# Hybrid diffusion trunk on one core: adaLN modulation section 1 summed on VectorE, with unit columns adding the partitions

## The edit

Section 1 is no longer multiplied on TensorE. In four places during the projections VectorE waits for a slot of section 1 and, for each of its two rows and each of the two conditions, multiplies 128 x 2048 weights by a per-partition number and adds them to a sum in SBUF (`sum_slot`). After the first half of the projection mo, TensorE adds the 128 partitions of both sums with a stationary operand that has one column of ones (`section_sums`); the transposes of section 1 follow the second half of mo. Section 2 takes the three places where section 1's slots were multiplied, and its own former places are empty. The sums lie in `pT1` and in the joined `mkT` and `mqT`. A ring slot of section 1 becomes free when VectorE has summed it. The number of weight loads, their order and their size stay as they were. The diff, without the declarations of semaphores:

```diff
...
         cT = sb("cT", [P, KD * NB + 30])
+        unit = sb("unit", [P, NB, 32])
         cols = sb("cols", [P, DEPTH, ROWS_L])
...
             og = sb("og", [P, NB, ML], where=mixer)
-            mkT = sb("mkT", [P, NB, MH, P], where=mixer)
-            mqT = sb("mqT", [P, NB, MH, P], where=mixer)
+            turned_heads = sb("turned_heads", [P, 2 * NB * MH * P], where=mixer)
             qT = sb("qT", [P, NB, 4, P], where=mixer)
             kT0 = sb("kT0", [P, NKV, P], where=mixer)
...
             pT1 = sb("pT1", [P, 4, 2, 2, P], where=mixer)
             W = sb("W", [P, 2, MH, NB, P], where=mixer)
+        mkT, mqT = (turned_heads[:, i * NB * MH * P:(i + 1) * NB * MH * P].rearrange("p (b h t) -> p b h t", b=NB, h=MH)
+                    for i in range(2))
         sq = work[:, 0:KD * TOK].rearrange("p (k t) -> p k t", k=KD)
...
             shid = sb("shid", [P, KF, SLOTS], where=experts)
+        sums = [pT1.ap().rearrange("p i j k t -> p (i j k t)"), turned_heads.ap()]
         xtok = ring[:, 5, 0:NB * D].rearrange("p (b d) -> p b d", b=NB)
...
                     if i < SEC_SLOTS - 1:
-                        sp.wait_ge(mod_read, (SEC_SLOTS - 1) * (SECTIONS * ml + ms) + i + 1)
+                        if ms == 1:
+                            sp.wait_ge(slot_summed, SEC_SLOTS * ml + i + 1)
+                        else:
+                            sp.wait_ge(mod_read, (SEC_SLOTS - 1) * ((SECTIONS - 1) * ml + ms // 2) + i + 1)
                     else:
...
 
+            def section_sums(l, s):
+
+                bank = begin(("modrow", l, s))
+                pe.wait_ge(slot_summed, SEC_SLOTS * (l + 1))
+                for b in range(NB):
+                    for g in range(4):
+                        mm = pe.matmul(bank[32 * g:32 * g + 32, :], unit[:, b, :], sums[b][:, g * WB:(g + 1) * WB],
+                                       start=(b == 0), stop=(b == NB - 1))
+                done(("modrow", l, s), mm)
+
             def section_columns(l, s):
...
                 max_rows(1)
-                project("mo")
+                project("mo", (0,))
+                section_sums(l, 1)
+                project("mo", (1,))
+                section_columns(l, 1)
 
...
                         done(((key, b), l), mm)
-                section_rows(l, 1, 0)
+                section_rows(l, 2, 0)
 
...
                     done((("ST", b), l), mm)
-                section_rows(l, 1, 1, 2)
+                section_rows(l, 2, 1, 2)
 
...
                     done((f"kT{b}", l), mm)
-                section_rows(l, 1, 3)
+                section_rows(l, 2, 3)
 
...
                     if i == 1:
-                        section_columns(l, 1)
+                        section_columns(l, 2)
                 taken(pe, ("qT0", l), ("kT0", l))
...
                     done((f"s0{par}", l), mm)
-                section_rows(l, 2, 0)
-
                 for i in range(4):
...
                     done((("C", h), l), mm)
-                section_rows(l, 2, 1, 2)
                 bank = begin(("nT", l))
...
                     done((("mlT", b), l), mm)
-                    if b == 0:
-                        section_rows(l, 2, 3)
-                section_columns(l, 2)
 
...
                     act.activation(og[:, b, :], bank[:, :], ACT.Exp, scale=-1.0).then_inc(free(key), 1)
+                    if b == 0:
+                        section_row(l, 1)
                 for b in range(NB):
...
 
-                section_row(l, 1)
+                section_row(l, 2)
                 for i in range(6):
...
                 ins.then_inc(free(key), 1)
-                section_row(l, 2)
 
...
             dve.memset(eps[:, :], EPS).then_inc(eps_set, 1)
+            dve.memset(unit[:, 0, 0:1], 1.0)
+            dve.memset(unit[:, 0, 1:32], 0.0)
+            dve.memset(unit[:, 1, 0:1], 0.0)
+            dve.memset(unit[:, 1, 1:2], 1.0)
+            dve.memset(unit[:, 1, 2:32], 0.0).then_inc(ones_set, 1)
             dve.memset(gbc[:, :, :], 0.0)
...
 
+            def sum_slot(l, i):
+
+                slot, n, _ = weights["mod", l, 1, i]
+                dve.wait_ge(slot_landed[slot], 16 * (n + 1))
+                w = ring[:, slot, :].rearrange("p (k n) -> p k n", k=SEC_ROWS)
+                for k in range(SEC_ROWS):
+                    for b in range(NB):
+                        c = cT[:, NB * (SEC_ROWS * i + k) + b:NB * (SEC_ROWS * i + k) + b + 1]
+                        at = 2 * SEC_SLOTS * SEC_ROWS * l + 2 * (SEC_ROWS * i + k) + b
+                        if i == 0 and k == 0:
+                            ins = dve.tensor_scalar(sums[b], w[:, k, :], c, None, ALU.mult)
+                        else:
+                            dve.wait_ge(summed_v, at - 1)
+                            ins = dve.scalar_tensor_tensor(sums[b], w[:, k, :], c, sums[b], ALU.mult, ALU.add)
+                        ins.then_inc(summed_v, 1)
+                dve.wait_ge(summed_v, 2 * SEC_SLOTS * SEC_ROWS * l + 2 * SEC_ROWS * (i + 1))
+                dve.sem_inc(slot_summed, 1)
+
             def scaled(square, b, lo, hi):
...
                 dve.memset(mv[:, :, :, MD:MD + 1], 1.0)
+                sum_slot(l, 0)
 
...
                     dve.tensor_copy(mq[:, b, :], bank[:, :]).then_inc(free(key), 1)
+                sum_slot(l, 1)
+                sum_slot(l, 2)
                 key = ("scanT", l)
...
                 gaps(1)
+                sum_slot(l, 3)
 
...
                         dve.tensor_tensor(heads, direct, turned, ALU.add).then_inc(qk_ready, 1)
+                    if b == 0:
+                        modulation_columns(l, 1)
                     bank = full(dve, key)
...
                     if i == 1:
-                        modulation_columns(l, 1)
+                        modulation_columns(l, 2)
                 for key, dst in ((("p11", l), pT1[:, 1, :, :, :].rearrange("p j k t -> p (j k t)")),
...
                 ins.then_inc(free(key), 1)
-                modulation_columns(l, 2)
                 dve.wait_ge(mod_ready, 2 * l + 2)
...
```

More of the change, by code:

```diff
@@ L344, in build @@
         names = ("ones_set cond_exp cond_silu mod_ready square_a xr_ready h_a h_v awr_ready sdot_ready log1p scan_diff scan_exp "
-                 "decay_exp decay_ready qk_sq qk_ssq qk_rstd qk_ready score_max prob_ready kw_ready head_ssq "
+                 "decay_exp decay_ready qk_sq qk_ssq qk_rstd qk_ready score_max prob_ready summed_v kw_ready head_ssq "
                  "head_rstd ml_ready n_ready c0_ready logit_max logit_exp mask_ready pick_ready gates_ready "
@@ L348, in build @@
         (ones_set, cond_exp, cond_silu, mod_ready, square_a, xr_ready, h_a, h_v, awr_ready, sdot_ready, log1p, scan_diff, scan_exp,
-         decay_exp, decay_ready, qk_sq, qk_ssq, qk_rstd, qk_ready, score_max, prob_ready, kw_ready, head_ssq,
+         decay_exp, decay_ready, qk_sq, qk_ssq, qk_rstd, qk_ready, score_max, prob_ready, summed_v, kw_ready, head_ssq,
          head_rstd, ml_ready, n_ready, c0_ready, logit_max, logit_exp, mask_ready, pick_ready, gates_ready,
@@ L357, in build @@
                 "spill_silu", "spill_act", "spill_down", "spill_back"))
+        slot_summed = sem("slot_summed")
         y_out, kv_out, m0_clear, eps_set = sem("y_out"), sem("kv_out"), sem("m0_clear"), sem("eps_set")
@@ L582, in _ @@
             pe.wait_ge(const_in, 16)
-            pe.wait_ge(ones_set, 3)
+            pe.wait_ge(ones_set, 4)
             pe.wait_ge(rows_in, 16 * ROW_LOADS * DEPTH)
```

## The computation

```python
def _modulation(cond, w_mod, b_mod):
    m = (jax.nn.silu(cond) @ w_mod + b_mod)[:, None, :]
    return jnp.split(m, 6, axis=-1)
...
    for l in range(DEPTH):
        sh1, sc1, gt1, sh2, sc2, gt2 = _modulation(c, w_mod[l], b_mod[l])
        h = _rmsnorm(x, g_mix[l]) * (1 + sc1) + sh1
        (aq, ak, av), (mq, mk, mv, ig, lf), og = _project(h, w_in[l], b_igate[l], b_fgate[l], g_q[l], g_k[l])
...
        x = (x + gt1 * _mixer_out(att, h_ml, og, g_mh[l], w_out[l])).astype(x_sample.dtype)
        h = _rmsnorm(x, g_ffn[l]) * (1 + sc2) + sh2
        x = (x + gt2 * _moe(h, w_router, b_router, w_e_gate[l], w_e_up[l], w_e_down[l])).astype(x_sample.dtype)
```

## Where the time went without the edit

| | before |
|---|---|
| median of 3 runs | 935.04 us (934.73 to 935.31) |
| profiled execution, its own time | 932.8 us |
| its span | 931.0 us |
| TensorE matmul busy | 854.8 us, 92% |
| VectorE busy | 277.5 us, 30% |
| ScalarE busy | 185.4 us, 20% |
| HBM traffic over the span | 310 GB/s mean, 424 to 430 GB/s in the slices with the experts |
| chain that ended last | TensorE 78%, DMA 8%, VectorE 7%, ScalarE 4% |
| granted TensorE clock, mean | 0.961 |

### One profiled run, no edit

One profiled execution on the slowest core, in us unless ns is written; L12 is line 12 of the kernel. 1 busy time (PEld: TensorE's weight loads), 2 busy tenths in 40 slices (PEclk: granted clock), 3 DMA queues, 4 the chain that ended last, 5 costly groups with the idle time before them and its releaser, 6 DMA issues.

```text
span 931.0 us, 10612 instructions
## 1 busy us (share of the span) xinstructions
PE 854.8 (92%) x4286; PEld 464.7 (50%) x4288; DVE 277.5 (30%) x522; ACT 185.4 (20%) x378; POOL 45.7 (5%) x50
## 2 busy tenths in 40 slices
PE   4699997799899999999979999959889999999996
PEld 2244655485545544555444465647654543455533
DVE  0202347613422222022230324672243222112222
ACT  3121214503211001010031212541231100101001
POOL 4000310100100000000000012000010000000000
PEclk9899999799899999999999999888979999999999
DMA  9994467555699999999994345925409999999991
GB/s 305 400 358 181 181 256 293 208 204 214 267 401 424 420 427 428 429 429 428 419 382 157 131 180 230 368 95 215 165 1 386 427 424 428 427 429 428 428 408 48
DMA packets 39684, 289.32 MB, mean 311 GB/s; under 512 B 3289, under 2 KB 5521, under 8 KB 21217
## 3 DMA queue, kind: packets, MB, share of 16 engines
q1 hardware_dynamic: 38000, 285.77, 75.3%
q0 software_dynamic: 1408, 2.97, 1.2%
q10 hardware_dynamic: 240, 0.08, 0.0%
HBM read 286.44 MB, written 2.37 MB: 310 GB/s over the span
## 4 chain that ended last, share of the span: by engine, by line
PE 78%; DMA 8%; DVE 7%; ACT 4%; issue 1%; SPq 1%; ACTq 0%; DVEq 0%
PE ps L898 22%; PE ps L615 17%; PE ps L926 11%; PE ps L886 6%; PE ps L821 6%; PE ps L935 5%; DMA ring<-in_w_e_up 5%; DMA ring<-in_w_in 4%; PE ps L541 3%; DVE og L1516 1%; DVE xT L1355 1%; PE ps L655 1%; ACT xe L1249 1%; PE ps L777 1%; PE ps L563 1%
## 5 line engine op out<-in xcount | busy, mean ns | idle before, releaser
L898 PE MATMUL ps<-ring,xe 128*64 128x512 f32 x1024 | 223.4, 593 | 0.6 <-DMA ring<-in_w_e_up 0.4
L615 PE MATMUL ps<-ring,hT 128*128 128x512 f32 (+1 forms) x384 | 157.2, 569 | 5.7 <-ACT hT L1083 3.6
L898 PEld LDWEIGHTS ps<-ring,xe 128*64 128x64 f32 x1024 | 74.8, 137 | 145.3 <-issue 145.0
L615 PEld LDWEIGHTS ps<-ring,hT 128*128 128x128 f32 x384 | 73.3, 193 | 85.7 <-issue 79.9
L926 PE MATMUL ps<-ring,hidT 128*64 128x512 f32 x512 | 113.4, 595 | 1.6 <-ACT hidT L1261 1.6
L1677 DVE COPY ye<-ps 128x512 f32<-128x512 f32 x16 | 11.1, 692 | 215.0 <-PE ps L926 215.0
L886 PE MATMUL ps<-pick,htok 128*128 (+1 forms) x512 | 68.2, 291 | 7.4 <-ACT xe L1249 3.5
L886 PEld LDWEIGHTS ps<-pick,htok 128*128 128x128 f32 x512 | 65.0, 204 | 11.9 <-ACT xe L1249 6.8
L926 PEld LDWEIGHTS ps<-ring,hidT 128*64 128x64 f32 x512 | 36.2, 137 | 67.4 <-issue 66.0
L935 PE MATMUL ps<-scat,ye 128*128 (+1 forms) x256 | 59.5, 385 | 1.8 <-DVE ye L1677 1.8
L541 PE MATMUL ps<-ring,cT 128*32 128x512 f32 x384 | 53.4, 687 | 5.7 <-DMA ring<-in_w_mod 5.7
(11 more groups left out here) (250 smaller groups left out, 652.4 us busy)
## 6 DMA issues: line engine op xcount, KB each, us to landing
ring<-in_w_e_gate SPq DMA_DIRECT2D x32, 2048.0 KB, 13.8
ring<-in_w_e_up SPq DMA_DIRECT2D x32, 2048.0 KB, 16.9
ring<-in_w_e_down SPq DMA_DIRECT2D x32, 2048.0 KB, 12.3
ring<-in_w_mod SPq DMA_DIRECT2D x24, 2048.0 KB, 8.9
ring<-in_w_in SPq DMA_DIRECT2D x10, 2048.0 KB, 20.0
ring<-in_w_out SPq DMA_DIRECT2D x4, 2048.0 KB, 14.3
ring<-in_w_in SPq DMA_DIRECT2D x2, 1024.0 KB, 16.8
C<-in_state_C POOLq DMA_DIRECT2D x2, 512.0 KB, 7.4
```

Of the source, the lines that this page charges most:

```text
L615: mm = pe.matmul(bank[:, 0:width], hT[:, k, b * P:(b + 1) * P], w[:, k, :], start=(k == 0), stop=(k == KD - 1))
L898: mm = pe.matmul(ps[1 + u][64 * j:64 * j + 64, :], xe[:, k, j * SLOTS:(j + 1) * SLOTS], w[j][:, k, :], start=(k == 0), stop=(k == KD - 1))
```

## Measured

Run time went up by 4.3%.

| | before | after |
|---|---|---|
| median | 934.88 us (934.01 to 935.31, 4 runs) | 974.3 us (974.01 to 977.18, 4 runs) |
| ratio | | 1.043, 95% interval 1.0409 to 1.0451 |
| profiled execution, its span | 931.0 us | 972.5 us |
| TensorE matmul busy | 854.8 us, 92% | 858.0 us, 88% |
| VectorE busy | 277.5 us | 352.0 us |

A forecast was written before the change was run, and what follows sets the result against it. The prediction took TensorE as nearly always busy around the change: scores 12 to 13 us late, less what is given back, net +10 us a layer, +20 us for two layers, giving 955 us, range 947 to 962.

The forecast's parts named there:

- TensorE is busy around the change, and gets no relief before the scores: Between mo and the attention scores: four slots stay filled, now with section 2; unit-column sums (1.9 us) and column transposes (0.7 us) added.
- VectorE's sums of the section's last slot (slot 3) end 9 us after VectorE is free, and TensorE waits 3.3 us: Inside mo: four passes of 2.2 us from 557.98 end near 567; mo's first half ends at 563.7, so TensorE waits.
- The adding of partitions costs 1.9 us and the idle time perhaps 1.7 us: Inside mo: eight unit-column matmuls, plus slower running after idle, helping move mo's end from 570.6 to about 577.
- Section 2's last load lands 18 us after the end of mo, and the scores come 2 us behind it: Before the scores: loads queued on mo's ring slot, 7.9 us then 5.2 us each; scores near 597, 12 to 13 us later.
- Net 2.5 us a layer are given back before the experts: After the scores: about 3 us from a removed slot, perhaps half lost at the output projection, and 1 us before probability transposes.
- The expert stage only shifts: Expert stage, behind the attention part of each layer: claimed only to move in time; no size given.
- The other side of the forecast: Sums ready before mo's first half ends, loads not holding TensorE: 2.6 us added, about 4.2 removed per layer; 931.8 us; faster 0.03.

## Looking back

### Why the prediction was wrong in size and right in direction

**The outcome and its main cause.** The change made the kernel slower by 39.4 us (934.9 to 974.3 us), where 20 us had been forecast (955 us, range 947 to 962). The attention scores start 16.1 us late in layer 0 and 20.3 us late in layer 1. Two things of the change do that, and each was taken away by itself. First, TensorE waits 6.41 us a layer inside the projection mo for sums that VectorE finishes late, and mo ends 10.6 and 12.3 us late: with all but two of VectorE's 16 passes a layer left out the kernel took 957.0 us (one run). Second, section 2 of the modulation weights now stands ahead of the scores while its last three loads wait for the ring slot of mo, and TensorE waits 4.7 and 5.8 us for them: with section 2 loaded into ring slots that come free earlier, in the same order of work, the kernel took 961.4 us. With all of section 2 put back behind the scores, which also takes 7.4 us of its own work from that place, it took 946.3 us.

Counted in spans, the kernel grew by 41.5 us where 20 us had been forecast. Of the 21.5 us between them about 10 us are the late end of mo, about 6 us a gain behind the scores that did not come, about 4 us lie ahead of the first projections of the two layers, and about 1 us between mo and the scores. So the mis-sized terms were above all the wait for VectorE's sums with the clock behind it, and the gain.

**TensorE is busy around the change, and gets no relief before the scores.** Right. The forecast said that four slots would still stand ahead of the scores, only of another section, and that the unit-column sums and transposes would be added. All of them are there in the trace, and over the whole kernel TensorE was busy 854.8 us before and 858.0 us after.

**VectorE's sums of the section's last slot (slot 3) end 9 us after VectorE is free, and TensorE waits 3.3 us.** This step failed, as too small: the passes took 12.1 us and the wait was 6.41 us. An undisturbed pass of 2048 elements takes 2.26 us from start to start (2.2 had been estimated), but the first two took 3.14 and 4.43 us. GpSimd's two multiplications of the decay weights by the causal masks ran there. In layer 1 the first ended at 580.00 us, and the pass begun at 579.00 ended 2.14 us after that; the second mask multiplication, begun at 580.31, ended 2.21 us after this pass, at 584.35, having taken 4.04 us instead of 2.34; and the pass begun at 582.07 ended 2.15 us after it. With the masks cut to 8 elements every pass took 2.34 us and the wait fell to 3.52 us, almost the forecast 3.3, and the kernel took 965.5 us (one run). The Trainium skill says in "SBUF — State Buffer", section "SBUF: two separate sides", that VectorE with two SBUF inputs and a GpSimd operation that reads SBUF contend for one port pair as an exclusive lock: the one that comes later is blocked for the whole instruction. By that rule each would wait for the other's end and then take about its own time, and the trace agrees: 2.14 to 2.21 us from one end to the next. Whoever schedules such passes has to look at GpSimd's row of the trace too; the forecast looked at VectorE's alone. The masks made 2.9 us of the 6.41 us wait.

**The adding of partitions costs 1.9 us and the idle time perhaps 1.7 us.** Right at full clock, too small after the long wait. The adding took 1.9 us where nothing was waited for ahead of it. After the 6.4 us wait TensorE had a granted clock of 0.50, the 1.2 GHz level, and the sums took 3.6 us and the second half of mo 7.6 and 8.1 us instead of 7.1. Together that is 2.1 and 2.7 us for the clock. So mo ended 10.6 us late in layer 0 (counted from the start of the layer's first projection) and 12.3 us in layer 1, where the first projection itself took 1.05 us more; 6 to 7 us had been forecast.

**Section 2's last load lands 18 us after the end of mo, and the scores come 2 us behind it.** Right in mechanism and nearly in size: the three loads are issued together at the end of mo (602.97 us in layer 1), TensorE stops waiting for the last of them 17.3 us after the end of mo in layer 0, and the scores start 19.2 us after it there and 21.8 us in layer 1, where 20 us had been forecast. The forecast put the scores 12 to 13 us late because it started this chain from an end of mo that came 4 to 6 us too early. The queue itself matters: with section 2 loaded into ring slots that VectorE frees during the projections TensorE had none of these waits.

**Net 2.5 us a layer are given back before the experts.** This step failed as well. The stretch from the scores to the output projection did become 2.0 and 1.6 us shorter. But the slots now gone were work for TensorE while it waited for VectorE: its wait there grew from 3.45 to 7.01 us, and the last slot, 3.6 us in the 6 us before the output projection, was missing too. The projection's first 64 records then took 16.2 and 16.4 us instead of 14.05, and at 203.3 to 207.0 us the granted clock was 0.50, where it had been 1.00 at the same place before. The forecast took half of one slot's gain for that loss; it was all of the gain, and 0.2 and 0.8 us more. With section 2 back in its old places the projection of layer 0 took 14.05 us again, at a granted clock of 1.00.

**The expert stage only shifts.** It did, within 0.4 us. Between the two layers 2.98 us appeared that nothing in the forecast had: TensorE stood idle for 2.99 us ahead of the sums for the second layer's first norm, though ScalarE had the first squares ready at 495.2 us and TensorE started at 498.9. Ahead of the first projection of layer 0 another 0.86 us appeared, which no run explains. All six experimental kernels show the wait between the layers too (2.78 to 3.03 us) and the kernel before doesn't. Its cause was not isolated.

**The other side of the forecast** was a faster kernel (931.8 us) if VectorE finished its sums before the middle of mo and the loads held nothing. Neither came true. When mo was run whole ahead of the sums, so that they were ready in time, the kernel still took 960.8 us: TensorE then waited 5.09 us for bank 7 of PSUM, the memory that takes TensorE's results, which VectorE frees after its query and key work. With section 2 put back as well it took 945.7 us, still 1.35% above the kernel before, and waited 5.90 us for a copy behind the same work. In both, that work took 1.7 us longer: two of VectorE's multiplications took 2.57 us instead of 0.89 while GpSimd multiplied mq. This second meeting was not taken away by itself. The work moved to VectorE found no free place at that point in any order tried, since VectorE's next steps, the query and key work and the copy of the turned mq, are on TensorE's path themselves. Not tried was VectorE's own order, with the passes of slot 3 behind the query and key work.

### What to carry to other kernels

An engine that is 30% busy over the whole kernel may have no slack in the one stretch where work is to go: read what that engine does next and who waits for it, and look at what GpSimd does in the same microseconds. When a section of loads changes its place in the order of use, follow each load back to the ring slot it goes into: here three loads, 5 to 6 us apart, hung on one slot that the change itself freed late. Filler on TensorE in front of a dense stage can also be what keeps the clock up: here the stage started at half clock without it, which cost 2.2 to 2.4 us, so count that before booking the filler's removal as a gain.

### What the runs showed of the hardware

- A VectorE pass with a weight operand and a running sum in SBUF (128 x 2048, float32) and GpSimd's 128 x 1024 multiplication stretched each other: 3.14 and 4.43 us instead of 2.34, and 4.04 us instead of 2.34. With GpSimd's part cut the passes were all 2.34 us.
- After 6.4 us of idle TensorE's granted clock was 0.50, and the 16 records of the unit-column sums took 3.6 us; without the idle time they took 1.9 us.
- The output projection's first 64 records took 14.05 us with filler ahead of it (granted clock 1.00 in its first 3.7 us) and 16.2 to 16.4 us without (0.50).
